# A streaming hybrid encoder step: inputs and cached keys in the layout that TensorE reads

**Profile.** How to read it: one execution, slowest core, us unless ns; L and a number is a source line. 1 busy time by engine, 2 the same in 40 slices (tenths; PEclk the granted TensorE clock), 3 DMA queues, 4 the chain that set the end, 5 groups by cost and what they waited for, 6 DMA issues and landing times.

```text
span 1358.4 us, 16294 instructions
## 1 busy us (share of the span) xinstructions
PE 1110.7 (82%) x5994; PEld 668.1 (49%) x5994; DVE 420.0 (31%) x959; ACT 311.1 (23%) x627; POOL 201.5 (15%) x226
## 2 busy tenths in 40 slices
PE   5999999996888778999899987799826777777760
PEld 3544555544777666665444566344423444443330
DVE  2002232334664655534421013233461111111115
ACT  2000466634232323210200012122101222222211
POOL 1000355500010100100200000000502222222224
PEclk9999999997998979999899998899857999999995
DMA  9211013101113111500736101542128999999975
GB/s 260 63 62 62 1 62 140 63 0 67 63 63 124 62 62 62 155 0 0 270 125 208 60 1 36 225 180 117 78 93 317 425 423 423 425 424 424 425 323 236
DMA packets 76939, 224.52 MB, mean 165 GB/s; under 512 B 18603, under 2 KB 27691, under 8 KB 68062
## 3 DMA queue, kind: packets, MB, share of 16 engines
q1 hardware_dynamic: 69092, 197.52, 38.2%
q0 software_dynamic: 7760, 26.22, 4.9%
q10 hardware_dynamic: 42, 0.17, 0.1%
HBM read 202.49 MB, written 21.40 MB: 165 GB/s over the span
## 4 chain that ended last, share of the span: by engine, by line
PE 54%; DMA 18%; issue 16%; DVE 7%; ACT 2%; POOL 1%; SPq 1%; DVEq 0%; POOLq 0%; ACTq 0%
PE bank L415 18%; DMA sb_W<-w_experts 16%; PE bank L411 15%; PE bank L2113 5%; PE bank L1074 3%; PE bank L1614 1%; PE bank L1684 1%; DMA sb_W<-cache_mem_v 1%; PE bank L721 1%; PE bank L741 1%; PE bank L357 1%; PE bank L1819 1%; PE bank L1079 1%; PE bank L1587 1%; PE bank L406 1%
## 5 line engine op out<-in xcount | busy, mean ns | idle before, releaser
L415 PE MATMUL bank<-sb_W,sb_act_a 128*128 128x512 f32 x480 | 218.5, 602 | 1.7 <-issue 1.0
L411 PE MATMUL bank<-sb_act_a,sb_W 128*128 128x512 f32 (+1 forms) x768 | 214.7, 438 | 1.3 <-DVE sb_act_a L343 1.3
L2113 PE MATMUL bank<-sb_W,sb_act_b 128*64 128x256 f32 x1088 | 127.2, 387 | 48.4 <-DMA sb_W<-w_experts 47.6
L411 PEld LDWEIGHTS bank<-sb_act_a,sb_W 128*128 128x128 f32 x768 | 116.6, 192 | 93.9 <-issue 92.0
L415 PEld LDWEIGHTS bank<-sb_W,sb_act_a 128*128 128x128 f32 x480 | 88.5, 192 | 101.0 <-issue 99.4
L2113 PEld LDWEIGHTS bank<-sb_W,sb_act_b 128*64 128x64 f32 x1088 | 83.3, 139 | 106.1 <-issue 42.9
L2168 DVE TENSOR_TENSOR sb_act_b<-bank,sb_act_b 128x128 f32<-128x128 f32 x34 | 9.9, 291 | 240.2 <-ACT sb_act_b L2141 240.2
L2124 PE MATMUL bank<-sb_W,sb_act_b 128*64 128x512 f32 x272 | 65.9, 604 | 15.7 <-DVE sb_act_b L2170 15.7
L1074 PE MATMUL bank<-sb_x 128*128 128x128 f32 x512 | 69.4, 287 | 9.7 <-DVE sb_x L1463 6.2
L1074 PEld LDWEIGHTS bank<-sb_x 128*128 128x128 f32 x512 | 62.9, 197 | 16.4 <-DVE sb_x L1463 6.6
L2088 POOL DMA_INDIRECT pair_rows<-sb_act_b,sb_attn x34 | 33.6, 988 | 218.2 <-ACT sb_act_b L2145 218.2
(11 more groups left out here) (383 smaller groups left out, 1471.5 us busy)
## 6 DMA issues: line engine op xcount, KB each, us to landing
sb_W<-w_experts SPq DMA_DIRECT2D x34, 2048.0 KB, 13.4
sb_W<-w_experts SPq DMA_DIRECT2D x34, 1024.0 KB, 12.9
sb_W<-w_in SPq DMA_DIRECT2D x7, 2048.0 KB, 8.3
sb_W<-cache_diff_k SPq DMA_DIRECT2D x8, 1024.0 KB, 5.1
sb_W<-cache_diff_v SPq DMA_DIRECT2D x8, 1024.0 KB, 7.3
sb_W<-cache_mem_k SPq DMA_DIRECT2D x8, 1024.0 KB, 4.8
sb_W<-cache_mem_v SPq DMA_DIRECT2D x8, 1024.0 KB, 6.9
sb_W<-pair_rows POOLq DMA_DIRECT2D x10, 512.0 KB, 8.1
```

The costliest lines, as they stand in the source:

```text
L411: mm = nc.tensor.matmul(out[:, 0:cols.stop - cols.start], slot(unit)[:, c, m * P:(m + 1) * P], src[:, c, cols], start=c == 0, stop=c == KC ...
L415: mm = nc.tensor.matmul(out[:, :], src[:, c, ja * P:(ja + 1) * P], w, start=c == 0, stop=c == KC - 1)
L2113: mm = nc.tensor.matmul(bank[2][64 * g:64 * g + 64, 0:256], xgT[k][:, c % 4, 64 * (c // 4):64 * (c // 4) + 64], w_gu(k)[:, c, g, :], start ...
```

**Old kernel.**

- median of three runs: 1359.4 us (1355.63 to 1361.46)
- the profiled execution's own time: 1360.26 us
- its span on the page: 1358.4 us
- PE busy: 1110.7 us, 82%
- DVE, ACT, POOL busy: 420.0, 311.1, 201.5 us
- granted TensorE clock, mean: 0.938

**Reference program.**

```python
h = rmsnorm(x, g_mix)                                     # x: (tokens, 1024)
dq, dk, dv, gqkv, ga, gb, gz = split(h @ w_in)            # 512, 512, 512, 1536, 4, 4, 512 columns
k_all = concat(past_k, dk); v_all = concat(past_v, dv)    # the sample's streams have a past
o_da  = softmax(q1 k1) v - lam * softmax(q2 k2) v         # 4 heads, chunk mask of 64 frames
c     = silu(causal_short_conv(gqkv))                     # width 4, with 3 old rows for a stream
o_g, s_new = gated_delta_rule(c, g, beta, s_prev)         # 4 heads of 128 x 128 state
x = x + concat(o_da, o_g * silu(gz)) @ w_out
x = x + cross_attn(rmsnorm(x, g_cross), mem_k, mem_v)     # 4 heads, 256 memory tokens
x = x + hier_moe(rmsnorm(x, g_ffn))                       # top 2 of 8 experts in the top one of 4 groups
return rmsnorm(x, g_final), dk, dv, conv tail, s_new, mem_k, mem_v
```

**Modification.** The change does three things on the core, and moves layout work to the host.

1. `x` is also given by channels (`x_columns`), and loaded chunk by chunk with the queries' weight. ACT and DVE multiply a chunk by its gain; PE makes three of the four query blocks from it before the norm is known. The tokens are loaded behind, for the squares alone. A product of ones with a diagonal matrix lays the reciprocal roots along a row; DVE scales the queries by it as it empties the banks, and `act_a` by it while PE makes the fourth block. The transposes of `x` go.
2. New keys are made by channels, in eight jobs of the queries' form, straight into `dk`; their transposes and copies go. The old convolution rows come already laid by channels. New keys and convolution tails leave in the core's layout, one transfer each, and the host reorders them. The list of jobs has 44 in place of 49 entries in this part, so that ACT and DVE swap their shares of the jobs behind it.
3. The cached keys of both attentions come with their keys transposed, as one array with the values. Stages `f0` to `f3` go in both; `sc` reads the loaded keys. Keys and values are still two transfers, now with 8 KB in a row for each partition.

```diff
-        [("dq", m, c) for m in range(4) for c in range(2)] + own("dk") + own("dv")
+        [("dk", m, c) for m in range(4) for c in range(2)] + own("dv")
...
+            elif n - 2 == UNIT["dq"]:
+                eng.wait_ge(st_pe["c7"], st_pe.after(0, "c7"))
...
+        def start_sync(sp):
+            wq = a["w_in"][0].rearrange("(c p) n -> p c n", p=P)[:, :, 0:512]
+            for c in range(KC):
+                sp.dma_start(act_a[:, c, :], a["x_columns"][:, c, :]).then_inc(s_first[c], 16)
+                sp.dma_start(slot(UNIT["dq"])[:, c, :], wq[:, c, :]).then_inc(s_first[c], 16)
+
+        def start_act(act):
...
+            for c in range(0, KC, 2):
+                act.wait_ge(s_first[c], 32)
+                nc.scalar.mul(act_a[:, c, :], act_a[:, c, :], gains[:, 0, c:c + 1]).then_inc(st_act.step(f"g{c}"), 1)
+            for t in range(NT):
+                act.wait_ge(s_x[t], 16)
...
+                nc.scalar.activation(scr[:, 2, :], x[:, t, :], ACT.Square, accum_out=ssq_x[:, t:t + 1]).then_inc(st_act.step(f"sq{t}"), 1)
...
+        def start_pe(pe):
...
+            for c in range(KC):
+                pe.wait_ge(s_first[c], 32)
+                s = st_dve if c % 2 else st_act
+                pe.wait_ge(s[f"g{c}"], s.after(0, f"g{c}"))
+                for m in range(3):
+                    for i, cols in enumerate(TOKENS):
+                        mm = nc.tensor.matmul(bank[2 * m + i][:, 0:cols.stop - cols.start], w[:, c, m * P:(m + 1) * P],
+                                              act_a[:, c, cols], start=c == 0, stop=c == KC - 1)
...
+            pe.wait_ge(st_dve["dg4"], st_dve.after(0, "dg4"))
+            for i, cols in enumerate(TOKENS):
+                mm = nc.tensor.matmul(bank[6 + i][:, 0:cols.stop - cols.start], C("ones"), diag[:, cols], start=True, stop=True)
+            mm.then_inc(st_pe.step("rb"), 1)
+            pe.wait_ge(st_dve["e21"], st_dve.after(0, "e21"))
+            for c in range(KC):
+                for i, cols in enumerate(TOKENS):
+                    mm = nc.tensor.matmul(bank[4 + i][:, 0:cols.stop - cols.start], w[:, c, 3 * P:4 * P],
+                                          act_a[:, c, cols], start=c == 0, stop=c == KC - 1)
+                mm.then_inc(st_pe.step(f"c{c}"), 1)
+
+        def start_dve(dve):
...
+            for t in range(NT):
+                dve.wait_ge(st_pool[f"rn{t}"], st_pool.after(0, f"rn{t}"))
+                nc.vector.tensor_scalar(diag[:, t * P:(t + 1) * P], ident, rstd_x[:, t:t + 1], None, ALU.mult).then_inc(st_dve.step(f"dg{t}"), 1)
+            dve.wait_ge(st_pe["rb"], st_pe.after(0, "rb"))
+            for i, cols in enumerate(TOKENS):
+                nc.vector.tensor_copy(rstd_row[:, cols], bank[6 + i][:, 0:cols.stop - cols.start]).then_inc(st_dve.step(f"rb{i}"), 1)
...
+            for m in range(3):
+                queries(m, 2 * m)
+            for c in range(KC):
+                dve.wait_ge(st_pe[f"c{c}"], st_pe.after(0, f"c{c}"))
+                nc.vector.tensor_tensor(act_a[:, c, :], act_a[:, c, :], rstd_row, ALU.mult).then_inc(st_dve.step(f"n{c}"), 1)
+            queries(3, 4)
...
-            if stage < 4:
-                f = stage
-                if f == 0:
-                    pe.wait_ge(s_kv[k], (b - k) * 16 + 32)
...
-                for i in range(4):
-                    mm = nc.tensor.transpose(quarters(bank[6])[:, i, :], kk[:, i, f * P:(f + 1) * P], ident)
-                mm.then_inc(das_pe.step(f"f{f}"), 1)
...
+            if stage == SC_STAGE:
+                pe.wait_ge(s_kv[k], (b - k) * 16 + 32)
+                pe.wait_ge(das_dve["q"], das_dve.after(b, "q"))
...
-        X_STAGES = [[0, 1], [2, 3], [4], [], [5], [6], [7], []]
+        X_STAGES = [[], [], [4], [], [5], [6], [7], []]
...
+            all_taken(sp, LAST_OF["dk"])
+            store(sp, a["new_diff_k"], attn[:, 2560:5120])
...
-            run_jobs(pe, ("dq", "dk", "dv"), act_a)
+            start_pe(pe)
+            run_jobs(pe, ("dk", "dv"), act_a, ready=lambda c: pe.wait_ge(st_dve[f"n{c}"], st_dve.after(0, f"n{c}")))
             pe.wait_ge(s_small, N_SMALL)
-            prep_pe_a(pe)
-            prep_pe_b(pe)
             da_pe(pe)
...
-            act.wait_ge(p_dve["tt2"], p_dve.after(0, "tt2"))
-            act.dma_start(a["new_conv_p"][0, 0], tails_tok[0:3, :]).then_inc(s_tails, 16)
-            act.dma_start(a["new_conv_s"][0].rearrange("b j c -> (b j) c"), tails_tok[3:27, :]).then_inc(s_tails, 16)
+            act.wait_ge(c_pool["tail1"], c_pool.after(11, "tail1"))
+            act.dma_start(a["new_conv"], tails.rearrange("p m c -> p (m c)")).then_inc(s_tails, 16)
```

More of the change, by code:

```diff
@@ L379, in co_chunk, with run_jobs @@
             return spare[c // 4][:, 512 * (c % 4):512 * (c % 4) + 512] if n == 0 else conv[:, 512 * c:512 * c + 512]
-        def run_jobs(pe, names, src, between=None, only=None, chunks=range(KC)):
+        def run_jobs(pe, names, src, between=None, only=None, chunks=range(KC), ready=None):
             at = -1
@@ L403, in run_jobs @@
                 for c in chunks:
+                    if ready is not None and at == 0:
+                        ready(c)
                     if what == "gab":
@@ new lines, in build_encoder_step @@
+        st_pool = steps("start_pool", "ms0 rn0 ms1 rn1 ms2 rn2 ms3 rn3 ms4 rn4")
+        ssq_x, rstd_x = little(NT), little(NT)
+        diag, rstd_row = scr[:, 0, 0:NT * P], scr[:, 1, 0:NT * P]
+        TOKENS = (slice(0, 512), slice(512, 640))
+        def start_sync(sp):
[3 more added lines that the diff above has]
+                sp.dma_start(slot(UNIT["dq"])[:, c, :], wq[:, c, :]).then_inc(s_first[c], 16)
@@ new lines, in start_pool @@
+        def start_pool(pool):
+            st_pool.arm(pool)
+            for t in range(NT):
+                v = slice(t, t + 1)
+                pool.wait_ge(st_act[f"sq{t}"], st_act.after(0, f"sq{t}"))
+                nc.gpsimd.tensor_scalar(rstd_x[:, v], ssq_x[:, v], 1.0 / D, EPS, ALU.mult, ALU.add).then_inc(st_pool.step(f"ms{t}"), 1)
+                pool.wait_ge(st_pool[f"ms{t}"], st_pool.after(0, f"ms{t}"))
+                nc.gpsimd.tensor_tensor(rstd_x[:, v], rstd_x[:, v], C("minus_half")[:, 0:1], ALU.pow).then_inc(st_pool.step(f"rn{t}"), 1)
@@ new lines, in start_dve, with queries @@
+        def start_dve(dve):
+            st_dve.arm(dve)
+            dve.wait_ge(s_gain, 16)
+            for c in range(1, KC, 2):
+                dve.wait_ge(s_first[c], 32)
+                nc.vector.tensor_scalar(act_a[:, c, :], act_a[:, c, :], gains[:, 0, c:c + 1], None, ALU.mult).then_inc(st_dve.step(f"g{c}"), 1)
+            dve.wait_ge(s_ident, 16)
+            for t in range(NT):
+                dve.wait_ge(st_pool[f"rn{t}"], st_pool.after(0, f"rn{t}"))
[3 more added lines that the diff above has]
+                nc.vector.tensor_copy(rstd_row[:, cols], bank[6 + i][:, 0:cols.stop - cols.start]).then_inc(st_dve.step(f"rb{i}"), 1)
+            dve.wait_ge(st_dve["rb1"], st_dve.after(0, "rb1"))
+            def queries(m, b):
+                for i, cols in enumerate(TOKENS):
+                    nc.vector.scalar_tensor_tensor(dq[:, m, cols], bank[b + i][:, 0:cols.stop - cols.start], 0.125, rstd_row[:, cols],
+                                                   ALU.mult, ALU.mult).then_inc(st_dve.step(f"e{m}{i}"), 1)
+            for m in range(3):
[4 more added lines that the diff above has]
+            queries(3, 4)
@@ L2488, in _ @@
             pool.wait_ge(s_ident, 16)
[L2489 to L2490 removed]
+            start_pool(pool)
             da_pool(pool)
@@ L2535 @@
     r = _run(nc, [arrays], core_ids=[0])
-    return tuple(r.results[0][name] for name, _ in OUTPUTS)
+    out = dict(r.results[0])
+    keys = out["new_diff_k"].reshape(P, H, NT * P).transpose(2, 1, 0)
+    out["new_diff_k_p"] = _np.ascontiguousarray(keys[:SEQ]).reshape(1, 1, SEQ, H, P)
+    out["new_diff_k_s"] = _np.ascontiguousarray(keys[SEQ:]).reshape(1, NB, TB, H, P)
+    tails = out["new_conv"].reshape(P, 12, 27).transpose(2, 1, 0).reshape(27, 1536)
+    out["new_conv_p"] = _np.ascontiguousarray(tails[:3]).reshape(1, 1, CONV - 1, 1536)
+    out["new_conv_s"] = _np.ascontiguousarray(tails[3:]).reshape(1, NB, CONV - 1, 1536)
+    return tuple(out[name] for name in (
+        "y_prompt", "y_sample", "new_diff_k_p", "new_diff_v_p", "new_conv_p", "new_gdn_p", "new_mem_k_p", "new_mem_v_p",
+        "new_diff_k_s", "new_diff_v_s", "new_conv_s", "new_gdn_s"))
```

242 lines of the change are left out of this document (92 added, 150 removed).

**Forecast.** PE was taken to bound the kernel, with 54% of the span and 18% in transfers. Terms −8.7 − 8.1 − 0.4 + 6.8 − 16.6 = −27.0 took 1360.3 to 1333 us, range 1317 to 1347.

**After the run.** The kernel now needs 1.5% less time.

The changed kernel takes 1339.0 us, the median of four runs (1332.73 to 1339.29), against 1357.8 for the kernel before beside it: a ratio of 0.9845, 95% interval 0.9815 to 0.9876. The profiled execution took 1339.29 us, its span is 1337.5, 20.9 less than the span before. The forecast was 1333, with 1317 to 1347 as its range.

The account below looks back on a forecast made before the run.

Parts of the forecast that it names:

- Start, −8.9: Kernel start up to the fourth query block's end: done at 49.5 us, 8.9 earlier than 58.42.
- Before attention, −8.1: Ahead of attention: −6.4 us as transposes and copies go, −1.7 as the first convolution job runs at full clock.
- Delta rule, +6.8: Delta-rule tiles: with less PE work, 5 us more at half clock in each of four tiles, costing 6.8 us.
- The sign that I named for my term: Delta rule: a mean clock of 0.83 in tiles 1 to 3 would show the +6.8 term.
- rival B: Delta rule: the clock does not fall any further, 0 in place of +6.8, 1326.5 us; chance 0.18.
- rival C: Delta rule: clock falls by the whole difference or somewhat more, +13.6 to +17, 1340 to 1344 us; chance 0.12.
- The −0.4: Delta-rule start: DVE no longer waits for the store of the convolution rows, −0.4 us.
- The cover at nothing: Delta rule: removed key transposes and copies stand where PE waits or in DVE's gaps, so direct gain taken as 0.
- rival E: Delta rule gets faster as DVE and ACT lose 32 copies: 2 us a tile, 1318 us; chance 0.09.
- Streams, −16.6: Cross-attention streams: 7 × 1.75 = 12.2 us from groups removed, and 4.4 in the first stream behind the cache wait.
- The rest, 0: Sample tile, memory, queries and experts keep their work: no change.

Follow-up runs that it names:

- mended start: Changed kernel with an idle ACT operation ahead of the first wait and the fourth query block in the banks the row of roots leaves: 1318.7 us.
- the caches alone: Kernel before with only the third part of the change, the cached keys of both attentions, and nothing else: 1342.5 us.

**Why the prediction was right where it was, and where it was not.**

**Direction and size.** The sum was −27.0 and the profiled execution gave −20.9. By the table above, 8.4 us are missing (2.5 of the start, 3.4 of the delta rule, 2.5 of a stretch that I had at 0), and 2.2 came beyond their terms (0.5 up to the first convolution product, 0.5 in attention, 1.2 from the streams on).

**Start, −8.9 against −6.45 at the first key job.** The mechanism was right: chunks and norm hidden, one gap ahead of the fourth block. Two sizes were off. The first product came at 7.27, not 5.5: ACT's table load, in the kernel before at 0.80 and under the wait for x, now stood behind the wait for the first chunk. The restart after the gap cost 2.9 (11.6 less 8.66), where I took 1.7 from the convolution's first products. The mended start took out 0.9 us of the first and nearly the whole of the second, as well as 2.5 of the gap itself (0.98 in place of 3.49): 6.1 us.

**Before attention, −8.1.** Right: the gap ahead of the scores fell to 0.68 us, and the first convolution job ran at full clock: its bank was emptied from 129.35 on, 7.6 us after the scores began, where it had been 9.6.

**Delta rule, +6.8 and −0.4.** The price was nearly right: in the second to fourth tile the changed kernel has some 35 us more at half clock than the one with the mended start, with the same instructions, and is 12.1 us longer, 0.35 us a us; I had read 0.33 from tiles 1 and 3. The step that failed is the one I had to choose, how much longer the low stretches get. I took half of the difference between the two tiles, 5 us a tile, as a fixed result of the lost work. In the profiled execution it was 10 us a tile; in three kernels with the same tiles it was 1 to 2. The sign that I named for my term, a mean clock of 0.83, came nearly true (0.80, 0.82, 0.82), but did not belong to it: 20 us more at half in four tiles make 0.86. The kernel before showed two lengths in its own rows (56.98 and 53.58 us), and I read them as two points of a scale and not as states that a shift may exchange. In the runs rival B (no fall) and rival C (the whole fall) both occur, at different starts.

The −0.4 came true as −0.3: DVE's fill stands 12.87 us behind the end of attention (301.82), where it stood 13.21.

```profile
314.69 0.48 DVE L1556 MEMSET sb_act_b<- 128x512 f32 x1 [0.54 <-issue]
```

PE's first transposes come 2.1 us earlier beyond that, ahead of the same work of DVE. So of the 12.2 us by which the four tiles are longer from PE's first row on, some 10 are lost.

**The cover at nothing.** That transposes and copies cost nothing in the tiles was not quite right. With the caches alone, the last three tiles take 163.9 us against 167.5 before, at about the same half clock (some 30 us in each): a direct gain of 1.2 us a tile, some 4 in four, where rival E had 8. In the changed kernel it hides in the term above: 41 us more at half at 0.35 are 14.5, and less 4 they are the 10 that were lost.

**Streams, −16.6 against −17.8.** Right, job by job: 9.74 us where 9.75 was forecast, and the wait for the caches stayed, at 11.73. At the first job behind the streams (it starts at 931.38, where it was 950.85, in a stage that itself starts 3.1 earlier) they had brought 16.4 us; the other 1.4 came in the routing and the experts, for which I had 0.

**The rest, 0 against +2.5.** PE's stretches at half clock between 548 and 844 are some 7 us longer in the records; at 0.33 that would make 2.3. I had put no clock term there, and no run tests it.

The lucky part should be said: the time lies in the range because the start, the stretch before attention and the streams, 32.6 us together where 33.4 were forecast, were worked out from rows. The delta rule could have put it at either end: with a few copies ahead of the tiles it came to 1324 or 1342, and the changed kernel itself ran from 1330.3 to 1339.6.

**What to carry to other kernels.**

Work that is hidden on TensorE may still be paid for by the clock: before a step is taken out of a chain with waits, compare equal tiles of the trace by their granted clock, and count what is left in the gaps. Where equal tiles come in two lengths, a shift ahead of them can move the time by more than the edit itself; fill the gaps with unread products that end before the wait does, and only then compare edits. Of a new first operation on ScalarE, look where its table load falls.

**What the runs showed of the hardware.**

An unread f32 transpose raised the clock as an unread product did (0.91, 0.94, 0.88, 0.97 in the same tiles), though the product shows twice the rows. In the profiled runs, three copies on VectorE ahead of the tiles, 1.1 us in the trace, took 38 us of half clock out of them, and eight, 2.8 us, put 7 us more in. With their gaps filled the tiles behind the first kept 2.4 GHz throughout, and the run-to-run spread fell from 9 us (1330.3 to 1339.6) to 4 (1311.2 to 1315.0), and with the mended start as well to 1.5 (1306.7 to 1308.2).
